# Two unused tensors in front of the split weights and the split operands: other start addresses modulo 128 bytes

### What does this kernel compute?

```python
h = modulate(x, lp["g_norm1"], sh1, sc1)
proj = h @ lp["w_in"]                       # 1024 x 5248
...
u = h @ lp["w_up"]                          # 1024 x 5632, then a convolution of width 3
return (jax.nn.silu(a) * v) @ lp["w_down"]  # 2816 x 1024
...
gate, up = jnp.split(x @ wi, 2, axis=-1)    # second block, twice a layer
return (jax.nn.silu(gate) * up) @ wo
```

### What does the change do?

Two tensors that nothing reads or writes are declared. The first has 24 fp32 values per partition (96 bytes) and stands in front of the split weights; the second has 16 (64 bytes) and stands in front of the region after them. The split weights then begin at a multiple of 128 bytes instead of 32 bytes past one. All that comes behind the second tensor, among it `crT`, `hlo`, `hhi` and the regions of the `b_` tensors, begins 64 bytes past a multiple of 128 instead of 32. What was declared ahead of them (`raw`, `consts` and others) stays where it was. No instruction changes otherwise.

```diff
+        sb("align_weights", [P, 24])
         half = SPLIT * SK * SN
         whi, wlo, modw = region(2 * half, [
             ("whi", 0, [P, SPLIT, SK, SN], F32R), ("wlo", half, [P, SPLIT, SK, SN], F32R),
             ("modw", 0, [P, 2 * MOD_SLOTS, SK, SN], F32)])
 
+        sb("align_operands", [P, 16])
         xn, gtB, crT, av, rsB, diag2, junk = region(3 * D, [
             ("xn", 0, [P, NT, D], F32), ("gtB", NT * D, [P, D], F32), ("crT", 0, [P, 2, 5, T], F32R),
             ("av", 0, [P, 2, 2, T], F32), ("rsB", 4 * T, [P, T], F32), ("diag2", 5 * T, [P, NT, P], F32),
```

### What does the profiler show before the change?

How to read it: one execution, slowest core, us unless ns; L and a number is a source line. 1 busy time by engine, 2 the same in 40 slices (tenths; PEclk the granted TensorE clock), 3 DMA queues, 4 the chain that set the end, 5 groups by cost and what they waited for, 6 DMA issues and landing times.

```text
span 2711.0 us, 46044 instructions
## 1 busy us (share of the span) xinstructions
PE 2535.8 (94%) x17246; PEld 2248.1 (83%) x17246; DVE 1598.6 (59%) x2386; ACT 1325.6 (49%) x2127; POOL 582.6 (21%) x430
## 2 busy tenths in 40 slices
PE   6999999999899996999999999997999899989997
PEld 5877899887689985875899799786898799758986
DVE  3655676567477755664777556445665644555454
ACT  3434565444546643435466444444544554445444
POOL 1111333210023322110223233020231232012311
PEclk8999999989999997999999999998999999989998
DMA  8575455546145553465555556562356466524663
GB/s 274 178 233 187 149 178 180 185 138 215 40 151 173 175 168 101 149 195 178 167 156 186 190 175 196 163 191 88 118 182 195 151 179 192 166 77 134 182 201 113
DMA packets 332945, 450.52 MB, mean 166 GB/s; under 512 B 28193, under 2 KB 207393, under 8 KB 332769
## 3 DMA queue, kind: packets, MB, share of 16 engines
q1 hardware_dynamic: 332400, 446.58, 52.3%
q0 software_dynamic: 368, 1.57, 0.2%
HBM read 446.99 MB, written 1.05 MB: 165 GB/s over the span
## 4 chain that ended last, share of the span: by engine, by line
PE 85%; DVE 7%; ACT 4%; issue 2%; DMA 1%; POOL 1%; SPq 0%; DVEq 0%; ACTq 0%; POOLq 0%
PE S L923 28%; PE S L914 22%; PE G L923 15%; PE G L914 9%; PE TB L976 3%; PE S L1005 2%; PE G L865 1%; PE G L1043 1%; DVE wlo L670 1%; ACT pp L1316 1%; ACT whi L664 1%; PE TB L889 1%; PE G L1028 1%; DVE nmx L1793 1%; PE TB L1086 1%
## 5 line engine op out<-in xcount | busy, mean ns | idle before, releaser
L670 DVE TENSOR_TENSOR wlo<-raw,whi 128x1024 fp32r<-128x1024 f32 (+4 forms) x630 | 797.0, 1275 | 747.4 <-ACT whi L664 743.7
L664 ACT CAST whi<-raw 128x1024 fp32r<-128x1024 f32 (+2 forms) x776 | 771.2, 1007 | 756.8 <-PE S L914 271.6
L923 PE MATMUL S<-hhi,whi 128*128 128x256 f32 x1952 | 554.1, 284 | 2.9 <-issue 1.8
L923 PE MATMUL S<-hlo,whi 128*128 128x256 f32 x1952 | 553.2, 283 | 0.0
L923 PE MATMUL S<-hhi,wlo 128*128 128x256 f32 x1952 | 553.1, 283 | 0.0
L670 POOL TENSOR_TENSOR wlo<-raw,whi 128x1024 fp32r<-128x1024 f32 (+3 forms) x146 | 336.0, 2301 | 789.9 <-ACT whi L664 789.1
L923 PEld LDWEIGHTS S<-hhi,whi 128*128 128x128 f32 x1952 | 375.6, 192 | 4.0 <-issue 3.7
L923 PEld LDWEIGHTS S<-hlo,whi 128*128 128x128 f32 x1952 | 375.6, 192 | 0.1
L923 PEld LDWEIGHTS S<-hhi,wlo 128*128 128x128 f32 x1952 | 375.5, 192 | 0.0
L923 PE MATMUL G<-hhi,whi 128*128 128x256 f32 x1088 | 309.8, 285 | 1.5 <-issue 1.5
L923 PE MATMUL G<-hlo,whi 128*128 128x256 f32 x1088 | 308.8, 284 | 0.0
(11 more groups left out here) (336 smaller groups left out, 4247.7 us busy)
## 6 DMA issues: line engine op xcount, KB each, us to landing
raw<-in_ffn_wi SPq DMA_DIRECT2D x352, 256.0 KB, 3.5
raw<-in_w_up SPq DMA_DIRECT2D x264, 256.0 KB, 3.5
modw<-in_w_mod SPq DMA_DIRECT2D x192, 256.0 KB, 4.9
raw<-in_w_in SPq DMA_DIRECT2D x192, 256.0 KB, 3.1
raw<-in_ffn_wo SPq DMA_DIRECT2D x160, 256.0 KB, 3.4
raw<-in_w_down SPq DMA_DIRECT2D x120, 256.0 KB, 3.2
raw<-in_a_wqkv SPq DMA_DIRECT2D x72, 256.0 KB, 2.9
raw<-in_w_o SPq DMA_DIRECT2D x48, 256.0 KB, 3.2
```

The source lines that it names most:

```text
L664: act.copy(whi[:, n0 % SPLIT, z, w], raw[:, n0 % RAW, z, w]).then_inc(hi_done, 1)
L670: eng.tensor_tensor(wlo[:, n0 % SPLIT, z, w], raw[:, n0 % RAW, z, w], whi[:, n0 % SPLIT, z, w].bitcast(F32), ALU.subtract)\
L923: mm = pe.matmul(out_[:, m * T:(m + 1) * T], w, x, start=first and c == 0 and m == 0 and z == 0, stop=last and c == kc - 1 and z == len(te ...
```

### How fast was the old version?

| | before |
|---|---|
| median of three runs | 2708.76 us |
| the profiled execution's own time | 2712.82 us |
| its span, first to last instruction | 2711.0 us |
| mean granted TensorE clock | 0.965 |
| PE busy | 2535.8 us, 94% |
| PE weight loads busy | 2248.1 us, 83% |
| DVE busy | 1598.6 us, 59% |
| ACT busy | 1325.6 us, 49% |
| POOL busy | 582.6 us, 21% |
| DMA | 450.52 MB, mean 166 GB/s |

### Did it help?

Change in run time: -0.23%.

| | before | after |
|---|---|---|
| median of 20 runs each | 2710.32 us | 2704.01 us |
| ratio, 95% interval | | 0.9977, 0.9971 to 0.9984 |
| the profiled execution's own time | 2712.82 us | 2704.51 us |
| its span | 2711.0 us | 2702.7 us |
| its mean granted clock | 0.965 | 0.971 |

What follows compares the result with a forecast made beforehand. TensorE was taken to bound the kernel, with 85% of the chain that ended last. The likeliest case, 0 on TensorE and 0 to -1 us on the loads, gave 2708 us, 8 times in 10 between 2685 and 2716.

Steps and rivals of the forecast that it cites:

- The likeliest case: Whole kernel: 0 on TensorE and 0 to -1 us on the loads, giving 2708 us; within 0.2% had chance 0.56.
- faster by over 0.2%: Whole kernel: the outcome of a time more than 0.2% shorter than before, given chance 0.26.
- TensorE bounds the kernel, and only a shorter access of TensorE can pay: Split products: TensorE holds 85% of the chain, ACT's splits are hidden, so only a shorter TensorE access can pay.
- Each pass has 13.3 ns beside its columns, a price of changing weights that every pass has and that stays: TensorE passes, 256 and 512 columns: same 13.3 ns rest, likelier from changing weights; 179 us if all of it went.
- The strongest way to slower: the two, no longer equal in phase, collide; 1 ns for each of 13,400 passes: Weights and operands, 64 bytes apart in phase, collide in reads or with the splits' writes: 13 us more, 2722 us.
- 0 to 1 us on the loads of the modulation weights: Modulation weights' copies keep TensorE waiting 13.4 us; writes a tenth faster would save 1.3 us; likeliest 0 to -1.

### Why was the prediction right in its range, and what it missed?

The forecast was no change, 2708 us, from 2685 to 2716. 20 runs of each gave 2704.01 us against 2710.32, ratio 0.9977 (0.9971 to 0.9984): inside the range. The likeliest case was within 0.2% of before, with a chance of 0.56; the 0.23% measured, 0.16 to 0.29 by its interval, lies across the edge between that case and "faster by over 0.2%", which had 0.26. That it came out so close is in part luck: a reason that was wrong for both sizes of pass gave two errors of opposite sign.

**The main cause.** What a pass costs beyond its columns hangs above all on how far the start of the moving operand is from the start of the held one, modulo 256 bytes. The change put the activations 64 bytes past the weights, where the two had been equal. The 9,984 passes with 256 activation columns moving against held weights fell from 120.0 to 117.8 ns in undisturbed stretches (120.2 to 118.2 as a mean over all at the full clock), 20 us less by the means; the 3,479 passes with 512 weight columns moving against held activations rose from 226.7 to 233.4 ns (227.4 to 233.8 as a mean), 22 us more. The 192 passes with 256 weight columns moving fell from 119.7 to 113.6 ns, 1 us less. The sum is about +1 us: two large effects, in opposite directions, that cancel. The 6.3 us measured are therefore no property of a pass. They go with the granted clock, as shown below.

**"TensorE bounds the kernel, and only a shorter access of TensorE can pay": right.** TensorE holds 86% of the chain after, and in the kernels tried the time went with the sum of the pitches. With weights at 0 and activations at 32 bytes modulo 128, and with weights at 32 and activations at 64, both 32 bytes apart, 256 columns took 116.7 ns and 512 took 233.3: by these 9,984 x 3.3 = 33 us less and some 22 to 23 more, and the kernels took 0.9963 and 0.9968 of the time, 10 and 9 us less. With both at a multiple of 128 bytes the pitches were those of before, and so was the time (1.0001). The splits of the other engines, whose targets moved, kept their length (ScalarE 1048 and 1049 ns, VectorE 1330 and 1329).

**"Each pass has 13.3 ns beside its columns, a price of changing weights that every pass has and that stays": the step that failed.** It took one number for both sizes: it was left over from two pitches after a slope drawn through the same two, so it was equal by construction, and the one trace had both kinds of pass at the same distance. After the change the rest was 11.1 ns for 256 columns and 20.1 ns for 512. In kernels that make such passes alone, with no other engine at work, it ran from 6.9 ns (256 columns, moving start 192 bytes ahead) to 20.9 ns (512 columns, 160 ahead). Near zero came out of the sum for another reason than the one given.

The Trainium skill, "TensorE: Matmul & The Clock Gate", in "Step-by-step: what each phase is for", says that loading the next weights takes no SBUF read bandwidth from the running matmul, as each has a read port of its own. Here the pitch of fp32r passes depended on the distance between the two operands, by up to 6.7 ns with all other engines idle, so on this point the measurement decides: the time of a pass did depend on where its weights lie relative to the columns that move. Whether the two meet in the reads, in the memory or in the array was not seen.

**"The strongest way to slower: the two, no longer equal in phase, collide; 1 ns for each of 13,400 passes": half of it happened.** It hit the 512 columns alone, with 6.7 ns and not 1, and the 256 columns gained. Equal starts modulo 256 bytes are the best place for 512 columns (226.7 ns) and the worst seen in the kernel for 256 (120.0). With the activations moved 128 bytes away from the weights the kernel was really slower, ratio 1.0023 (1.001 to 1.0037): 232.5 ns with 512 columns, and with 256 columns 118.6 in some stretches and 120.0 in others, though tensors, sizes and distances were the same. So the distance is the main thing for 256 columns, and not the only one.

**"0 to 1 us on the loads of the modulation weights": right in size, nothing came.** TensorE waited 13.4 us for them before and 14.3 after.

**What the prediction did not have: the clock.** In the runs whose clock is on record the kernel before had 0.964 to 0.968, median 0.966, over 27 runs, and the kernel after 0.966 to 0.972, median 0.971, over 19. Taken at 0.966 to 0.968 alone, the kernel before is at 2709.0 us (mean of 19 runs) and the kernel after at 2708.8 (mean of 4): at equal clocks there is no difference to speak of, as the passes' sum says. A straight line through the runs of each kernel falls by 1.4 and 1.2 us for each 0.001 of clock, and the medians are 0.005 apart: 6 to 7 us, all that was measured. In the two profiled executions TensorE was at the lower level for 192 us before and 159 after. One place of several where they part is a pause of TensorE near 1550 us, with 7 of these 33 us. View by windows, that stretch, the kernel before:

```profile
1530.00:1545.00 15.00, 15.00 (x68) 12.43 (x67) 3.48 (x4) 5.43 (x6) 3.69 (x2) 1.00 0.57 166
1545.00:1560.00 15.00, 11.20 (x55) 9.58 (x54) 11.69 (x20) 8.24 (x15) 5.01 (x6) 0.77 0.69 228
```

And the kernel after:

```profile
1530.00:1545.00 15.00, 15.00 (x66) 12.06 (x65) 5.36 (x5) 5.29 (x6) 1.29 (x1) 1.00 0.62 189
1545.00:1560.00 15.00, 10.47 (x85) 9.63 (x84) 12.01 (x20) 8.39 (x16) 5.38 (x6) 1.00 0.64 203
```

TensorE is idle for about 4 us of those 15 in both. Before, the granted clock then fell to its lower level of 1.2 GHz for part of the stretch (0.77 as a mean) and 55 passes were made; after, it stayed at 2.4 GHz and 85 were made. This one place does not set the mean: the kernel with both starts at a multiple of 128 bytes also stayed at 2.4 GHz there, and its profiled execution had 0.966 all the same. Why the changed kernel gets the higher clock in most of its runs was not tested. The kernel with operands 128 bytes away from the weights had it too (median 0.970), the other three did not (0.966 to 0.967), so it does not follow from being fast; that the pauses fall at other moments is an idea, not a finding.

### What carries over to other kernels?

Where two operands of a long stream of fp32r passes can be placed freely, look at the distance between held and moving start modulo 256 bytes, not at the alignment of either, and read the pitch of each kind of pass from the starts in the timeline, since kinds with the roles swapped can want opposite distances. Read it in several stretches: with 256 columns one distance gave two pitches. A difference of nothing in the total may be two large ones; sum by kind of pass before calling a change neutral. And for a change of under half a per cent, compare runs at equal granted clock before crediting it to the code.

### What did the runs show of the hardware that was not expected?

- The pitch of an fp32r pass with its own weight load varied with where the operands start by 6.4 ns, from 113.6 to 120.0 (256 columns), and by 6.7 ns, from 227.5 to 234.2 (512 columns), with all other engines idle.
- The period is not 128 bytes: starts equal modulo 128 but 128 apart modulo 256 gave 232.5 ns with 512 columns in the kernel where equal modulo 256 gave 226.7.
- With 512 columns the distance alone told the pitch in all pairs and kernels tried, within about 1 ns. With 256 it did not: with the starts 128 bytes apart one kernel showed 118.6 and 120.0 ns in different stretches, and among passes made alone two pairs 192 bytes apart modulo 256 took 113.6 and 117.8 ns.
- By the passes alone, a moving start 192 bytes ahead with 256 columns (114.4 ns) and 64 ahead with 512 (229.2 ns) would go together, since they are one placement seen from its two roles: operands 192 bytes past the weights. As an estimate, 9,984 x 5.6 less 3,479 x 2.5 ns would be some 47 us less than before; with the 117.8 ns that one pair showed at the same distance it would be 9,984 x 2.2 less 9, some 13 us. The 192 passes of the changed kernel that stood at that distance with 256 columns took 113.6 ns. The placement was not tried in the kernel.
